# Denominator products in four column groups, and a new order of VectorE's work behind them

**Profiler page.** How to read it: one execution, slowest core, us unless ns; L and a number is a source line. 1 busy time by engine, 2 the same in 40 slices (tenths; PEclk the granted TensorE clock), 3 DMA queues, 4 the chain that set the end, 5 groups by cost and what they waited for, 6 DMA issues and landing times.

```text
span 459.0 us, 6725 instructions; the slowest of 8 cores (453.9 to 459.0 us)
## 1 busy us (share of the span) xinstructions
PE 415.3 (90%) x1950; PEld 308.0 (67%) x1950; DVE 363.3 (79%) x612; ACT 251.5 (55%) x386; POOL 30.5 (7%) x20
## 2 busy tenths in 40 slices
PE   1599997999999999999988899997995999999992
PEld 0179886999843444956436688886673888888871
DVE  1058638688979899689799997999887799899884
ACT  1076632455332739751856341385675787788762
POOL 0000000000000000000434472000000000000000
PEclk9999998999899999999999799998999899999997
DMA  7998695710999999996184358838999899999951
GB/s 181 316 333 289 221 289 204 255 49 1 275 329 339 279 333 325 326 360 248 50 275 185 108 182 278 302 101 292 329 337 317 278 288 338 345 333 306 333 208 46
DMA packets 33302, 116.88 MB, mean 255 GB/s; under 512 B 3953, under 2 KB 4209, under 8 KB 33266
## 3 DMA queue, kind: packets, MB, share of 16 engines
q1 hardware_dynamic: 33266, 116.45, 77.5%
HBM read 115.91 MB, written 0.52 MB: 254 GB/s over the span
## 4 chain that ended last, share of the span: by engine, by line
PE 65%; DVE 15%; issue 6%; ACT 5%; DMA 5%; SPq 2%; DVEq 1%; ACTq 0%
PE bank L497 42%; PE bank L519 11%; DMA early<-wts 3%; DMA early<-xtc 2%; DVE wlo L1302 2%; DVE t L1692 2%; PE bank L653 2%; PE bank L716 2%; PE bank L727 2%; ACT whi L952 2%; DVE xa_lo L1345 2%; ACT xa_hi L987 1%; DVE acc L1365 1%; SPq L471 1%; DVE T L1702 1%
## 5 line engine op out<-in xcount | busy, mean ns | idle before, releaser
L952 ACT CAST whi<-raw 128x1024 fp32r<-128x1024 f32 x106 | 110.0, 1051 | 43.7 <-PE bank L497 32.5
L1302 DVE TENSOR_TENSOR wlo<-raw,whi 128x1024 fp32r<-128x1024 f32 x100 | 121.7, 1243 | 15.2 <-ACT whi L952 13.3
L497 PE MATMUL bank<-xa_hi,whi 128*128 128x396 f32 (+2 forms) x128 | 42.3, 330 | 0.0
L497 PE MATMUL bank<-xa_lo,whi 128*128 128x396 f32 (+2 forms) x128 | 41.8, 326 | 0.0
L497 PE MATMUL bank<-xa_hi,wlo 128*128 128x396 f32 (+2 forms) x128 | 41.5, 324 | 0.0
L497 PE MATMUL bank<-whi,h2T_hi 128*128 128x512 f32 x88 | 35.2, 400 | 3.3 <-DVE h2T_lo L1824 3.3
L497 PE MATMUL bank<-P_hi,whi 128*128 128x512 f32 x80 | 32.6, 408 | 4.2 <-DVE T L1721 4.2
L1325 DVE SCALAR_TENSOR_TENSOR junk<-raw,cBx 128x1024 bf16<-128x1024 f32 x22 | 30.6, 1425 | 6.7 <-DMA raw<-wts 6.7
L497 PE MATMUL bank<-wlo,h2T_hi 128*128 128x512 f32 x88 | 34.8, 396 | 0.0
L497 PE MATMUL bank<-whi,h2T_lo 128*128 128x512 f32 x88 | 34.8, 395 | 0.0
L497 PE MATMUL bank<-P_lo,whi 128*128 128x512 f32 x80 | 32.0, 400 | 0.0
(11 more groups left out here) (316 smaller groups left out, 841.9 us busy)
## 6 DMA issues: line engine op xcount, KB each, us to landing
raw<-wts SPq DMA_DIRECT2D x160, 512.0 KB, 8.8
mid<-wts SPq DMA_DIRECT2D x25, 512.0 KB, 9.3
raw<-xnat SPq DMA_DIRECT2D x10, 512.0 KB, 6.8
early<-wts SPq DMA_DIRECT2D x9, 512.0 KB, 14.7
raw<-xtc SPq DMA_DIRECT2D x7, 396.0 KB, 13.8
gain<-gains SPq DMA_DIRECT2D x3, 512.0 KB, 9.9
hown<-xot SPq DMA_DIRECT2D x1, 528.0 KB, 13.6
early<-xtc SPq DMA_DIRECT2D x2, 264.0 KB, 4.9
```

The source lines that it names most:

```text
L497: i = mm(dst, lhs[a], rhs[b], start=(first and step == 0), stop=(last and step == 2))
L952: nc.scalar.copy(whi[n % NSPLIT][:, :], raw_of(un)[:, :]).then_inc(s["hi_made"], 1)
L1302: v.tensor_sub(lo[:, :], raw_of(un)[:, :], hi[:, :].bitcast(F32)).then_inc(made[PLACE[un][0]], 1)
```

**Timings so far.**

| what | before |
|---|---|
| time, three runs | 460.18, 461.32, 461.22 us; median 461.22 |
| profiled execution | 460.52 us; span of its slowest core 459.0 us |
| spans of the eight cores | 453.9 to 459.0 us |
| PE, DVE, ACT, POOL busy | 90%, 79%, 55%, 7% of the span |
| DMA | 116.88 MB, 255 GB/s on average |
| raw<-wts loads | 160 of 512 KB, median 8.8 us from issue to landing |

**Reference program.**

```python
s   = einsum('bhtd,bhsd->bhts', qc, kc) * exp(log_d - m_t)
num = einsum('bhts,bhsv->bhtv', s, vc) + w_prev * einsum('bhtd,bhdv->bhtv', qc, C)
den = sum(s, -1) + w_prev * einsum('bhtd,bhd->bht', qc, n)
h   = num / maximum(abs(den), exp(-m_t))        # two directions, added
y_a = rmsnorm(h, head_g) * sigmoid(o)
y_b = gelu(u) * (w_sp @ rmsnorm(gelu(vb), vnorm_g) + b_sp)
merged = sigmoid(ga) * (y_a @ w_pa) + sigmoid(gb) * (y_b @ w_pb)
xs  = xs + g1x * (merged @ w_out)
xs  = xs + g2x * swiglu(modulate(rmsnorm(xs, norm2_g), sh2x, sc2x))
mod_x = silu(c) @ w_ada + b_ada                 # shifts, scales, gates; sc2x is the second scale
```

**Modification.** Each denominator product writes one of four groups of 32 rows of the bank, in turn; the weight columns are padded from 24 to 32 with zeros, and the products that bring the rows to tokens add the four groups through a matrix with four identities. On VectorE two of the eight ADA_SCORES tiles stand ahead of the chain that the denominators feed, two come in its middle, four behind it. The wait for T_sum stands at the third of the eight context tiles. The additions of the context part to T stand among the weighings, where they stood behind eight of ten; the low part of xn 0 follows the sixth addition. The high parts of xn 0 and 1 on ScalarE, and the low part of xn 1 on GpSimd, come two or three chunks earlier.

```diff
 # TensorE
+            def den_of(n, cols, scores):
+                at = slice(DROWS * (n % 4), DROWS * (n % 4 + 1))
+                return mm(B[4][at, :], cols, scores, start=(n < 4), stop=(n >= NCH + 1 - 4))
             for c in range(1, NCH):
-                mm(B[4][0:3 * HD, :], e_cols[:, c, :], S[:, c, :], start=(c == 1), stop=False)
+                den_of(c - 1, e_cols[:, c, :], S[:, c, :])
             pe.wait_ge(s["po_made"], 2)
-            mm(B[4][0:3 * HD, :], e_cols[:, 0, :], dG[:, 0:HEADS, :], start=False, stop=False)
-            mm(B[4][0:3 * HD, :], own_cols[:, :], dG[:, HEADS:HD, :], start=False, stop=True).then_inc(s["den_done"], 1)
+            den_of(NCH - 1, e_cols[:, 0, :], dG[:, 0:HEADS, :])
+            den_of(NCH, own_cols[:, :], dG[:, HEADS:HD, :]).then_inc(s["den_done"], 1)
...
-                i = mm(by_token[:, :, h], den_rows[:, h * P:(h + 1) * P], cst[0:3 * HD, C_ID + h:C_ID + 3 * HD:HEADS],
+                i = mm(by_token[:, :, h], den_rows[:, h * P:(h + 1) * P], cst[:, C_DEN + h:C_DEN + 3 * HD:HEADS],
...
-            pe.wait_ge(s["T_sum"], KT)
             for nd, d in enumerate(CTX_TILES):
...
+                if d == 4:
+                    pe.wait_ge(s["T_sum"], KT)
 # ScalarE
-            nc.scalar.copy(den_rows[:, :], B[4][0:3 * HD, :]).then_inc(s["den_out"], 1)
+            nc.scalar.copy(den_rows[:, :], B[4][:, :]).then_inc(s["den_out"], 1)
...
-                if c in (LC - 3, LC - 2):
-                    high(("xn", c - LC + 3))
+                if c in (3, 4):
+                    high(("xn", c - 3))
 # GpSimd
-                if c == LC - 2:
+                if c == LC - 4:
                     low(("xn", 0), ("xn", 1))
 # VectorE
             low_of("o", 0, 8)
-            ada_tiles(ADA_SCORES)
+            ada_tiles(ADA_SCORES[:2])
...
             diagonal(dG, ud8[:, :], s["d_made"])
             diagonal(tmp, r8[:, :], s["d_made"])
+            ada_tiles(ADA_SCORES[2:4])
...
             dve.wait_ge(s["den_made"], 1)
+            ada_tiles(ADA_SCORES[4:])
...
-            for n in range(4):
+            for n in range(2):
                 weigh(n + 2, n)
             dve.wait_ge(s["gb_sig"], 2)
             for half in range(2):
                 at = slice(half * HALF, (half + 1) * HALF)
                 dve.wait_ge(*taken(("pb", 4 * half + 3)))
                 v.tensor_tensor(pbg[:, at], B[2 + half][:, :], pbg[:, at], ALU.mult).then_inc(s["gb_used"], 1)
-            for n in range(4, LC - 2):
-                weigh(n + 2, n)
-            low(("xn", 0))
+            weigh(4, 2)
             dve.wait_ge(s["T_sum"], KT)
             for nd, d in enumerate(CTX_TILES):
...
                     .then_inc(s["T_made"], 1)
+                if nd in (2, 4):
+                    weigh(4 + nd // 2, 2 + nd // 2)
+                if nd == 5:
+                    low(("xn", 0))
+            weigh(LC - 1, LC - 3)
             weigh(LC, LC - 2)
```

More of the change, by code:

```diff
@@ L169 @@
 C_ID, C_ONE, C_UF, C_UB, C_NF, C_NB, C_SEL = 0, 128, 256, 384, 512, 640, 768
-NCONST = C_SEL + 16
+C_DEN = C_SEL + 16
+NCONST = C_DEN + 3 * HD
+DROWS = 32
 V_N1, V_N2, V_ADA, V_KW, V_QW, V_KB, V_QB, V_GB, V_BS = 0, 8, 16, 64, 84, 104, 108, 112, 113
@@ L295, in build_program @@
     rs8 = sb_at("rs8", [P, HD], c0 + 9696)
-    den_rows = sb_at("den_rows", [3 * HD, HALF], c0 + 5248)
+    den_rows = sb_at("den_rows", [P, HALF], c0 + 5248)
     ybT = sb_at("ybT", [P, KT, P], c0 + 9728)
@@ L320, in build_program @@
     msk = sb("msk", [P, NMASK])
-    wgs = place(2 * KT * 80 * 4)
+    wgs = place(4096 + NCH * DROWS * 4)
     wg_hl = sb_at("wg_hl", [P, KT, 80], wgs, F32R)
@@ L325, in build_program @@
     t1 = sb_at("t1", [P, 2, HALF], wgs)
-    e_cols = sb_at("e_cols", [P, NCH, 3 * HD], wgs + 4096)
-    own_cols = sb("own_cols", [P, 3 * HD])
+    e_cols = sb_at("e_cols", [P, NCH, DROWS], wgs + 4096)
+    own_cols = sb("own_cols", [P, DROWS])
     wg = sb("wg_t", [P, KT, 16])
@@ L1599, in _ @@
                 own_v(v.memset(cols[:, :, at], value))
+            own_v(v.memset(e_cols[:, :, 3 * HD:DROWS], 0.0))
+            own_v(v.memset(own_cols[:, 3 * HD:DROWS], 0.0))
             own_v(v.memset(own_cols[:, 0:2 * HD + HEADS], 0.0))
@@ L1868, in constants @@
         out[i, C_SEL + i] = out[64 + i, C_SEL + i] = 1.0
+    for i in range(P):
+        if i % DROWS < 3 * HD:
+            out[i, C_DEN + i % DROWS] = 1.0
     return out
```

**Forecast.** TensorE was taken to set the pace around the change; denominators come 5 to 7 us sooner, but late pb loads and additions start the latent products 1 to 4 us later: 463.3 us, range 459.5 to 467.5 us.

**Effect.** The kernel now needs 1.2% more time.

| | before | after |
|---|---|---|
| median, four runs each | 461.27 us | 466.9 us (466.26 to 467.93) |
| ratio, 95% interval | 1 | 1.0122 (1.01 to 1.0144) |
| spans of the cores, profiled execution | 453.9 to 459.0 us | 457.7 to 466.4 us |

The change costs 5.6 us. Runs in which the cores of a die were granted a lower clock are left out of all comparisons.

What follows compares the result with a forecast made beforehand.

Steps and rivals of the forecast that it cites:

- what the late loads cost: Buffers freed late: first pb load at about 221 us instead of 209.39, TensorE idle near 10 us, then a lower clock.
- VectorE waits longer for pb: VectorE ahead of the first latent unit's low part: a longer wait for pb, given no size of its own.
- The four products behind the chain: Last four second-scale products on VectorE after the denominators' chain: 4 x 1.15 = 4.6 us, weights starting at 224 to 225.5 us.
- The pb products: Eight pb units on TensorE and the products between them: end at 241 to 244 us instead of 238.8.
- products come behind the denominators: Follow-up rival, VectorE: any product behind the denominators delays the weighings; 463 to 465 or 465 to 468 us by run; no chance given.
- Around the change TensorE sets the pace: Denominator products on TensorE, near 9.5 us, should take 2.5 to 5 us in column groups, reaching VectorE 5 to 7 us sooner.
- The order of the steps: Chain ends at 219.5 to 221 us, weights start at 224 to 225.5, TensorE then idles near 10 us for pb.
- The second cost: VectorE ahead of the first latent unit's low part: six additions to T, 4.2 us, with one 2.6 us weighing fewer.
- TensorE's gap: TensorE's wait before 254.5 us for the context part added to T: the change's last part removes it; 4.2 us.

**Why the prediction had the way right and the size wrong.**

The forecast was 2.1 us more; measured were 5.6 us more (466.9 against 461.27 us, ratio 1.0122, 1.01 to 1.0144). "The stage" below is the time from the first of the eight second-scale products on VectorE to the first latent product on TensorE, the median of eight cores; "the denominators' chain" is VectorE's work from reading the denominators to the finished own weights, ahead of the weighings; "the T sums" are eight additions to T on VectorE, between the first weighings and the rest, which need products that TensorE runs behind the first pb unit.

**The main cause.** The change moved four second-scale products on VectorE behind the denominators' chain, and their weight tiles lie in the buffers that the pb loads take next, in order. The first pb load went out at 222.36 us instead of 209.39, and TensorE stood still for 11.59 us, where it had waited 1.2 us in all for pb on the slowest core. With all eight products put back ahead of the chain, and the rest of the change kept, that wait was gone and the ratio was 1.0034: about 4 of the 5.6 us. With only the five products ahead whose tiles lie in those buffers, and three still behind the denominators, it was 1.0024. Where instead the additions to T were put back and the products left late, the wait was 12.5 us and two runs took 465.64 and 466.57 us.

**The step that failed: what the late loads cost.** The prediction had the low part of xn 0 end at 255.5 to 258.5 us and the latent products start 1 to 4 us later. The low part ended at 260.1 us, the stage grew by 4.8 us (51.03 to 55.79), and the 144 latent products behind it took another 0.6 us (35.11 to 35.67 on the slowest cores). Of the forecast 2.1 us, 1.6 were the additions to T against one weighing fewer, so 0.5 us was left for the late products, net of what the earlier denominators give; they cost 2.9 us of the stage (55.79 against 52.87 with all eight products ahead). Their way was foreseen, but "VectorE waits longer for pb" had no price. These 2.9 us fall in two parts. The T sums began 1.2 us later after the first product (29.3 instead of 28.1 us, medians), as they waited for TensorE. From there to the end of the low part VectorE then needed 26.1 us instead of 24.4: with ScalarE and GpSimd held up by the same products, three of GpSimd's subtractions ran in a row beside a weighing (four steps took 2.78 instead of 1.13 us), and the second half of pb came 0.27 us late to its gating. This division is read from the timelines; no run separates its causes.

**What else was mis-sized on the way.** The four products behind the chain, 4 x 1.15 = 4.6 us in the forecast, took 6.4 us (219.23 to 225.65), because the first ran 3.05 us beside a subtraction of GpSimd. Before the change the same subtraction stretched the first four weighing steps (2.96 us, rows below), so the weighings lost nothing by it; but now it stood ahead of the release of the first buffer, and the first pb load went out at 222.36 us instead of the forecast 221. The pb products, forecast to end at 241 to 244 us, ended at 245.1, with the first unit at 3.75 instead of 1.88 us and the row sums behind it at 2.87. The timeline before, GpSimd and VectorE:

```profile
222.94 5.13 POOL L1263 TENSOR_TENSOR wlo<-raw,whi 128x1024 fp32r<-128x1024 f32 x2 [222.25 <-ACT whi L952]
...
226.03 2.96 DVE L1692 SCALAR_TENSOR_TENSOR t<-uB,e,t 128x128 f32<-128x128 f32 x4 [0.18 <-DVE Wown L1678]
```

**It isn't that products come behind the denominators.** With the five of those buffers ahead and three directly ahead of the weighings, four cores on which no tile came late started the weighings 0.6 us later than after the change, and still reached the latent products 3.8 us sooner (51.9 to 52.0 us of stage against 55.79). The total of that kernel was 465.4 us all the same, set by cores on which VectorE had waited for its tiles. On one of them the stage was 3.4 us longer: 1.6 us in the products that waited, the rest behind them, where TensorE's products ran at a granted clock of 0.57 and VectorE waited for them. So this reading rests on the cores where no tile came late, not on the total. With the five ahead, two in the middle of the chain and one behind it, two such cores took 50.09 and 50.22 us, less than the 51.03 before.

**"Around the change TensorE sets the pace" was wrong.** I read it from the chain of waits before, which runs through the denominator products. But VectorE had ended its eight products at 212.7 us, just when the denominators came, as the prediction itself notes: two engines arrived together, and the chain shows only one. With the column groups alone the products fell from about 9.5 to under 3 us and the time did not move (1.0, 0.9975 to 1.0025): TensorE waited 4.93 us for VectorE, and ran at the lower clock afterwards, 3.75 us for what had taken 1.88.

**The order of the steps held.** The chain ended at 219.0 us (219.5 to 221 forecast), the weighings began at 225.65 us (224 to 225.5), and the pb wait was 11.6 us (near 10).

**The second cost was named, and near its size.** Six additions to T ahead of the low part of xn 0 were counted against one weighing fewer, 4.2 against 2.6 us, so 1.6 us. With all eight products ahead, with and without the new order of the additions, the stage took 52.87 and 50.93 us: 1.9 us for the rearrangement as a whole. It did not close TensorE's gap: 4.46 us remained, ended by the low part instead of an addition. One group of four weighing steps took 3.98 us instead of 1.13, beside GpSimd's low part of xn 1; that ran at nearly the same time as before (254.34 against 254.81 us), but VectorE was then adding to T. How the 1.9 us divide between the additions and this group wasn't separated.

**The way in which the late loads act is double.** The T sums on VectorE waited 4.43 us on the slowest core. With the products that they need put ahead of pb on TensorE the wait vanished, 3.62 us of waiting stood at the pb gating (VectorE's multiplication of pb by its gate) instead, and the ratio was still 1.0088. Removing the wait that is seen gave back 1.6 us of the stage; removing its source, the late loads, gave back 2.9.

**What to carry to other kernels.**

Before a piece of filler work is moved later, look up which buffer its operand occupies and which load takes that buffer next: in a ring with one queue that issues in order, as here, one late reader delays every load behind it. Where the chain of waits passes through one engine, see when the others would have been ready; an engine that arrives in the same tenth of a microsecond can cap the gain at nothing, as VectorE did here. An engine made early may then wait, lose its clock, and give back what it won: here TensorE waited 4.93 us and then took 3.75 us for products of 1.88.

**What the runs showed of the hardware that was not expected.**

- Products with 32 columns in four column groups ran side by side: 17 records within 2.33 us, where each took 0.43 us in turn (7.84 us for 18). The Trainium skill, "TensorEngine Tiling (Array Packing)", section "Key Properties", says that tiles load weights and multiply in parallel; the trace agrees.
- VectorE work with two operands in SBUF is stretched beside a subtraction of GpSimd: 1.22 to 3.05 us for a second-scale product, which ended 1.1 us after GpSimd did (222.28 and 221.19 us), and 1.13 to 3.98 us for four weighing steps. The eight additions to T in the kernel before, which read one operand from PSUM, took 5.34 us from 253.64 us on, 734 ns each, though GpSimd subtracted for 2.38 us from 254.81 us on. The Trainium skill, "SBUF — State Buffer", section "SBUF: two separate sides", says that VectorE with two SBUF inputs and GpSimd take one pair of ports in turn, each for a whole instruction; both readings agree with it.
- A wait of TensorE was followed by slower products. With the column groups alone it waited 4.93 us; the granted clock was 0.50 from 215 to 220 us, the lower level, and four products of 1.88 us took 3.75.
